# Two transformer-like blocks in one kernel: the pieces and sums of the modulation vectors issued in other units

## The chip, the core and the metric

The kernel runs on one core of a Trainium2 chip, as one program. Five engines work side by side, each through its own instructions in order: TensorE (PE; its weight loads are shown as PEld), VectorE (DVE), ScalarE (ACT), GpSimd (POOL) and SyncE (SP, which here only issues transfers). They wait for each other through semaphores. The metric is the device time in microseconds of one execution; lower is better.

## What is computed

The reference is one hybrid state-space and pooling block, followed by an mLSTM and attention block, each with a feed-forward part, on 512 tokens of 1024 features, all in fp32. What matters here is where the modulation vectors enter:

```python
mod = (jax.nn.silu(c) @ w_ada[i] + b_ada[i])[:, None, :]
shift_m, scale_m, gate_m, shift_f, scale_f, gate_f = jnp.split(mod, N_MOD, axis=-1)
h = rmsnorm(x, norm_mix_w[i]) * (1.0 + scale_m) + shift_m
x = x + gate_m * hybrid_mixer(h, ...)
h = rmsnorm(x, norm_mlp_w[i]) * (1.0 + scale_f) + shift_f
x = x + gate_f * (jnp.square(jax.nn.relu(h @ w_up[i])) @ w_down[i])
```

The second block makes six such vectors from `c_2` and `w_ada_2` in the same way. So there are 12 vectors of 1024 values, s = 0 to 11, each the product of a vector of 1024 values with a 1024 x 1024 matrix. Vectors 0 and 1 are needed at the very start, 2 at the end of the first mixer, 3 and 4 before the first feed-forward part, 5 in it, 6 and 7 before the second block's projections, 8 after its mixer, 9 and 10 before its feed-forward part, 11 at the very end.

## The kernel before

All large products are cut into 136 units of 2048 weight columns x 128 rows at most. The weights of a unit arrive in one transfer into `raw` (two buffers), ScalarE rounds them to `w_hi` (L937), GpSimd forms the rest `w_lo = raw - w_hi` in four instructions (L511), and TensorE does `project(u, 0)` and `project(u, 1)`, the two halves of the unit: 24 matmuls of 512 columns each, as three products (hi x hi, lo x hi, hi x lo) for each block (L642 and L646). The results go to four banks `main`, which ScalarE and VectorE empty in `evict`.

The units, by number: 0 DT; 1 to 26 the projections X0, X1, BC, Z0, Z1 of four groups with the state-space work of the group before, and the branch products Y0, Y1; 27 to 30 U (the pooling projections); 31, 32 Y0 and Y1 of the last group; 33 to 36 GS; 37 PW; 38 to 41 GP; 42 to 45 BP; 46 to 49 OUT; 50 to 57 UP and 58 to 65 DN (first half of the feed-forward part), 66 to 73 UP and 74 to 81 DN (second half); 82 to 97 the second block's mixer (KV to WO); 98 to 108 FU, 109 to 116 FD, 117 to 127 FU, 128 to 135 FD. The four DN (and FD) results take two units each, and only the second is emptied.

Everything else is a list of small steps that `plan_steps` hangs onto the units: `before` a unit, in its middle (`mid`, between the two halves) and at its `end`. Every engine walks the same lists in the same order and issues its own share of each step, so the place of a step in the lists is its place in the program order of every engine. Nothing is reordered later.

Two kinds of step make vectors 2 to 11. `ada_piece` p (80 of them, eight for each vector): ScalarE issues the transfer of the next piece's 512 KB (L1049), after waiting until VectorE has used the piece before this one (there are two buffers); VectorE waits for the transfer of this piece and adds `ada_raw * c` to `ada_acc`, 128 x 1024 (L1445; the first of a vector is the multiplication L1443). `ada_sum` s: TensorE adds the partitions of `ada_acc` with eight matmuls of one column into bank `auxB` (L670), after waiting for the last piece (`ada_ready`) and for the bank to be free; VectorE adds the bias (L1460) and forms the factor.

```python
for p in range(80):
    mid[1 + p].append(("ada_piece", p))
    if p % 8 == 7:
        end[1 + p].append(("ada_sum", p // 8 + 2))
```

So before, unit 1 + p has piece p in its middle, and the sums stand at the end of units 8, 16, 24, 32, 40, 48, 56, 64, 72 and 80. Bank `auxB` is also used by the state-space scores (L716), whose values VectorE turns into `decay` (L1543).

Of the kernel before, what the change touches and what calls it, by code (L numbers as in the profile page):

```python
# [167 lines left out]
    return out  # L168


def plan_steps(units):

    before, mid, end = ({u.n: [] for u in units} for _ in range(3))
    at = {}
    for u in units:
        at.setdefault(u.name, []).append(u.n)

    def find(name, g=0):
        return at[name][g]

    def square_sums(norm, units_of):

        for pair, n in enumerate(units_of[:-1]):
            mid[n + 1].append(("sumsq", (norm, pair)))
        return [("sumsq", (norm, KD // 2 - 1))]

    def all_sums(norm):
        return [("sumsq", (norm, pair)) for pair in range(KD // 2)]

    before[0] += all_sums(0) + [("norm", 0)]  # L190
    mid[find("X0")] += [("dt_turn", 0), ("dt_gates", 0)]
    mid[find("X1")] += [("dt_sums", 0)]
    for g in range(GROUPS):
        for t in range(4):
            (end, mid)[t % 2][find("X0", g) + (t + 1) // 2].append(("xs_turn", (g, t)))
        end[find("BC", g)] += [("silu", g)]
        end[find("Z0", g)] += [("b_turn", g)]
    for g in range(GROUPS):
        n = find("Z1", g)
        for i in range(TC):  # L200
            end[n + i].append(("ssd_scores", (g, i)))
            end[n + i + 1].append(("ssd_out", (g, i)))
            mid[n + i + 2].append(("ssd_turn", (g, i)))
    n = at["U"][3]
    for t in range(KD):
        (end, mid)[t % 2][n + (t + 1) // 2].append(("window", t))
    before[at["UP"][0]] += square_sums(1, at["OUT"]) + [("norm", 1)]
    before[at["KV"][0]] += square_sums(2, at["DN"][9::2]) + [("norm", 2)] + all_sums(3) + [("norm", 3)]
    mid[at["QA0"][0]] += [("rope_k", 0)]
    mid[at["GA"][0]] += [("rope_q", 0), ("rope_q", 1)]  # L210
    end[at["GA"][0]] += [("rope_q", 2), ("rope_q", 3), ("ml_gates", 0)]
    mid[at["QK"][1]] += [("ml_columns", 0)]
    for hd in range(MH):
        (end, mid)[hd % 2][at["QK"][3] + (hd + 1) // 2].append(("k_turn", hd))
    n = at["GA"][0]
    for q in range(2 * TC):
        end[n + q + 1].append(("att_out", q))
    for q in range(2 * TC):
        mid[n + q + 1].append(("att_turn", q))
        end[n + q].append(("att_scores", q))  # L220
    end[at["V1"][0]] += [("ml_scores", 0)]
    mid[at["O0"][0]] += [("ml_out", 0), ("ml_scores", 1)]
    end[at["O0"][0]] += [("ml_out", 1), ("ml_scores", 2)]
    mid[at["O1"][0]] += [("ml_out", 2), ("ml_scores", 3)]
    before[at["WO"][0]] += [("ml_out", 3)] + [("join", c) for c in range(TC)]
    before[at["FU"][0]] += square_sums(4, at["WO"]) + [("norm", 4)] + all_sums(5) + [("norm", 5)]
    last = square_sums(6, at["FD"][9::2]) + [("norm", 6)]
    for p in range(80):
        mid[1 + p].append(("ada_piece", p))
        if p % 8 == 7:  # L230
            end[1 + p].append(("ada_sum", p // 8 + 2))

    rank = ["silu", "b_turn", "ssd_out", "ssd_scores", "xs_turn", "ssd_turn"]
    for steps in (*mid.values(), *end.values()):
        steps.sort(key=lambda s: rank.index(s[0]) if s[0] in rank else len(rank))
    order = [s for u in units for s in before[u.n] + mid[u.n] + end[u.n]] + last
    return before, mid, end, last, order
# [18 lines left out]
def build(nc, stream, w_ada, w_ada2, x_in, params_in, consts_in, out):  # L256
    units = plan_units()
    before, mid, end, last, order = plan_steps(units)

    bank_use, used = {}, {b: 0 for b in "ABCD"}  # L260
# [1628 lines left out]
```

How the kernel before makes its waits and increments, by code:

```python
        @block.sync  # L460
        def _(sp):
            def load_unit(u):
                s = u.n % 2
                if u.n >= 2:
                    sp.wait_ge(lo_done, u.n - 1)
                k = u.kn * u.cols
                sp.dma_start(raw[:, s, 0:k], stream[u.n, :, 0:k]).then_inc(raw_in[s], 16)
            sp.dma_start(par[:, :], params_in).then_inc(par_in, 16)
            sp.dma_start(con[:, :], consts_in).then_inc(par_in, 16)
            sp.dma_start(x[:, :, :], x_in).then_inc(x_in_sem, 16)
            AHEAD = 4
            for s in (1, 0):
                load_unit(units[1 - s])
                for k in range(KD):
                    i = KD * (1 - s) + k - AHEAD
                    if i >= 0:
                        sp.wait_ge(first_in[i % KD], 16 * (i // KD + 1))
                    sp.dma_start(ada_first[:, KD * s + k, :],
                                 w_ada[P * k:P * (k + 1), ADA_COLS * s:ADA_COLS * (s + 1)]).then_inc(first_in[k], 16)
            for u in units:
                if u.name == "OUT" and u.tag == 2:
                    sp.wait_ge(mx_lo, KD)
                    sp.dma_start(x[:, :, :], x_in).then_inc(x_back, 16)
                if u.n >= 2:
                    load_unit(u)
            for k in range(KD):
                sp.wait_ge(x_ready, 5 * KD + k + 1)
                sp.dma_start(out[:, k, :], x[:, k, :]).then_inc(out_done, 16)
            sp.wait_ge(out_done, 16 * KD)
```

## Time and profile before

| | |
|---|---|
| median of 3 runs | 1956.31 us (1954.99 to 1957.58) |
| the profiled execution, its own time | 1956.86 us |
| its span in the trace | 1955.1 us |
| PE busy | 1740.2 us (89%) |
| DVE busy | 889.1 us (45%) |
| ACT busy | 624.0 us (32%) |
| POOL busy | 772.4 us (40%) |
| DVE L1445, the pieces 128x1024 | x70, 108.7 us, 1553 ns each |
| transfers of the pieces on ACT's queue | x80, 512 KB, 3.9 us to landing |
| transfers of the unit weights on SP's queue | x119, 1024 KB, 4.8 us to landing |
| chain that ended last, by engine | PE 65%, DVE 17%, ACT 6%, POOL 5% |

The span is the stretch that the trace covers; the execution's own time is 1.8 us longer. Matmuls are pipelined: one of 512 columns shows as about 395 ns but starts every 0.23 us, so a half of a unit (24) takes 5.5 us. In the rows, "x16" at a sum is eight matmuls and their eight weight loads. PEclk is the granted TensorE clock as a share of 2.4 GHz; 0.50 is its lower level, 1.2 GHz.

### The profile page before, as it was taken

To read this page: it belongs to the slowest core of one execution; us is meant where nothing else is said; L and a number is where in the kernel's file an instruction comes from. 1 tells how busy PE (TensorE), PEld (TensorE's weight loads), DVE (VectorE), ACT (ScalarE), POOL (GpSimd) and SP (SyncE) were. 2 spreads that over 40 slices of the span, in tenths; PEclk is the share of its full clock that TensorE was granted. 3 is DMA by queue.
4 is the path that set the end of the run, shared out by engine and by line. 5 is a ranking of instruction groups with operands and counts; after the bars stand their busy time and mean duration, and the time that the engine had idled before them with its cause. 6 is when DMAs were issued, how large, how long until landed. Compare 5 with 4: busy or idle time off the path is not lost.

```text
span 1955.1 us, 21087 instructions
## 1 busy us (share of the span) xinstructions
PE 1740.2 (89%) x7804; PEld 1394.1 (71%) x7804; DVE 889.1 (45%) x1292; ACT 624.0 (32%) x787; POOL 772.4 (40%) x634
## 2 busy tenths in 40 slices
PE   3898988989987999799999996978877699999995
PEld 1586877768776887588888883767766378788874
DVE  5557575664756324643224235453362643204324
ACT  2433233232322322332123213344323344324421
POOL 1253544444543445254444451322215144444441
PEclk7899999999998999899999996988898799999997
DMA  8232222223233435144434430211101122232221
GB/s 309 65 118 77 76 87 97 98 68 127 79 115 108 152 129 195 63 142 157 144 118 154 148 108 21 87 44 65 44 22 44 43 86 87 88 110 93 81 89 56
DMA packets 35236, 195.24 MB, mean 100 GB/s; under 512 B 3904, under 2 KB 4032, under 8 KB 19648
## 3 DMA queue, kind: packets, MB, share of 16 engines
q1 hardware_dynamic: 23616, 151.96, 21.4%
q10 hardware_dynamic: 11520, 41.95, 6.9%
q8 instruction: 63, 1.03, 0.2%
q14 instruction: 37, 0.30, 0.1%
HBM read 191.79 MB, written 2.10 MB: 99 GB/s over the span
## 4 chain that ended last, share of the span: by engine, by line
PE 65%; DVE 17%; ACT 6%; POOL 5%; issue 4%; DMA 2%; DVEq 0%; SPq 0%; ACTq 0%; POOLq 0%
PE main L646 50%; PE main L642 8%; POOL w_lo L511 5%; ACT w_hi L937 2%; DVE tmp L1280 2%; PE auxB L670 1%; DVE rstd L1480 1%; DMA raw<-stream 1%; DVE tmp L1420 1%; DVE h_lo L1510 1%; DVE ada_acc L1445 1%; DVE decay L1543 1%; DMA ada_first<-w_ada 1%; PE auxD L662 1%; DVE tmp L1305 1%
## 5 line engine op out<-in xcount | busy, mean ns | idle before, releaser
L511 POOL TENSOR_TENSOR w_lo<-raw,w_hi 128x512 fp32r<-128x512 f32 (+1 forms) x525 | 690.5, 1346 | 918.9 <-ACT w_hi L937 918.9
L646 PE MATMUL main<-h_hi,w_hi 128*128 128x512 f32 (+1 forms) x1144 | 460.5, 403 | 37.0 <-DVE h_lo L1510 16.4
L646 PE MATMUL main<-h_lo,w_hi 128*128 128x512 f32 (+1 forms) x1144 | 452.6, 396 | 0.0
L646 PE MATMUL main<-h_hi,w_lo 128*128 128x512 f32 (+1 forms) x1144 | 452.1, 395 | 0.0
L937 ACT ACTIVATE w_hi<-raw 128x2048 fp32r<-128x2048 f32 (+3 forms) x136 | 249.2, 1833 | 244.4 <-PE main L646 207.9
L646 PEld LDWEIGHTS main<-h_hi,w_hi 128*128 128x128 f32 (+1 forms) x1144 | 218.5, 191 | 101.1 <-issue 26.1
L646 PEld LDWEIGHTS main<-h_hi,w_lo 128*128 128x128 f32 (+1 forms) x1144 | 218.1, 191 | 48.2 <-issue 0.8
L646 PEld LDWEIGHTS main<-h_lo,w_hi 128*128 128x128 f32 (+1 forms) x1144 | 218.6, 191 | 42.9
L1420 DVE SCALAR_TENSOR_TENSOR tmp<-main,par,tmp 128x511 f32<-128x511 f32 x88 | 65.9, 749 | 190.3 <-ACT tmp L1026 188.8
L1445 DVE SCALAR_TENSOR_TENSOR ada_acc<-ada_raw,cs,ada_acc 128x1024 f32<-128x1024 f32 x70 | 108.7, 1553 | 22.0 <-DMA ada_raw<-w_ada 14.0
L642 PE MATMUL main<-w_hi,h_hi 128*128 128x512 f32 (+1 forms) x256 | 104.5, 408 | 9.6 <-DVE h_lo L1510 6.8
L642 PE MATMUL main<-w_hi,h_lo 128*128 128x512 f32 (+1 forms) x256 | 101.4, 396 | 0.0
L642 PE MATMUL main<-w_lo,h_hi 128*128 128x512 f32 (+1 forms) x256 | 101.2, 395 | 0.0
L646 PE MATMUL main<-f_hi,w_hi 128*128 128x512 f32 x256 | 101.1, 395 | 0.0
L646 PE MATMUL main<-f_lo,w_hi 128*128 128x512 f32 x256 | 100.9, 394 | 0.0
L646 PE MATMUL main<-f_hi,w_lo 128*128 128x512 f32 x256 | 100.9, 394 | 0.0
L1280 DVE SCALAR_TENSOR_TENSOR tmp<-main,half,tmp 128x511 f32<-128x511 f32 (+2 forms) x96 | 71.8, 748 | 29.5 <-ACT tmp L947 27.0
L646 PE MATMUL main<-g_hi,w_hi 128*128 128x512 f32 x176 | 69.7, 396 | 0.3
L646 PE MATMUL main<-g_hi,w_lo 128*128 128x512 f32 x176 | 69.5, 395 | 0.0
L646 PE MATMUL main<-g_lo,w_hi 128*128 128x512 f32 x176 | 69.5, 395 | 0.0
L1374 DVE TENSOR_TENSOR tmp<-tmp 128x512 f32<-128x512 f32 x32 | 24.3, 760 | 98.3 <-ACT f_hi L998 98.2
L642 PEld LDWEIGHTS main<-w_hi,h_hi 128*128 128x128 f32 x256 | 52.0, 203 | 22.8 <-issue 8.9
(308 smaller groups left out, 2437.0 us busy)
## 6 DMA issues: line engine op xcount, KB each, us to landing
raw<-stream SPq DMA_DIRECT2D x119, 1024.0 KB, 4.8
ada_raw<-w_ada ACTq DMA_DIRECT2D x80, 512.0 KB, 3.9
ada_first<-w_ada SPq DMA_DIRECT2D x16, 512.0 KB, 6.8
raw<-stream SPq DMA_DIRECT2D x8, 768.0 KB, 4.2
raw<-stream SPq DMA_DIRECT2D x8, 640.0 KB, 3.8
x<-x_in SPq DMA_DIRECT2D x2, 2048.0 KB, 10.4
out<-x SPq DMA_DIRECT2D x8, 256.0 KB, 2.0
con<-consts SPq DMA_DIRECT2D x1, 480.0 KB, 3.8
```

Of the source, the lines that this page charges most:

```text
L511: ins = nc.gpsimd.tensor_tensor(w_lo[:, s, a:b], raw[:, s, a:b], w_hi[:, s, a:b], ALU.subtract)
L642: ins = nc.tensor.matmul(bank[:, 0:u.cols], a[:, ka_, chunk(t)], w[:, k, :], start=start, stop=stop)
L646: ins = nc.tensor.matmul(bank[0:n, :], w[:, k, col:col + n], a[:, ka_, :], start=start, stop=stop)
L662: ins = nc.tensor.matmul(aux["D"][:, :], ones, tmp[:, k % 2, :], start=(k == 0), stop=(k == KD - 1))
L670: ins = nc.tensor.matmul(bank[:, t:t + 1], acc[:, chunk(t)], ones[:, 0:1], start=True, stop=True)
L937: run_act(w_hi[:, s, 0:k], raw[:, s, 0:k], ACT.Copy).then_inc(hi_done, 1)
L1280: ins = stt(acc[:, d:SEQ], bank[:, 0:SEQ - d], w[:, 3 - d:4 - d], acc[:, d:SEQ], ALU.mult, ALU.add)
L1305: stt(dst, tmp[:, 2 + cn % 2, :], 1.0, acc, ALU.add, ALU.mult).then_inc(conv_s, 1)
L1374: link(tt(tmp[:, 2 + n % 2, :], tmp[:, n % 2, :], tmp[:, n % 2, :], ALU.mult))
L1420: link(stt(acc[:, d:SEQ], bank[:, 0:SEQ - d], wt, acc[:, d:SEQ], ALU.mult, ALU.add))
L1445: link(stt(acc, src, c, acc, ALU.mult, ALU.add))
L1480: link(nc.vector.reciprocal(rstd[:, :], rstd[:, :]))
```

## The change

A function `ada_slots` gives each of the 80 pieces a unit and a place, and `plan_steps` uses it. A sum stands at the end of the unit in which the last of its eight pieces stands.

```diff
+def ada_slots(at):
+
+    both = (0, 1)
+    u0, up0, dn0 = at["U"][0], at["UP"][0], at["DN"][0]
+    up1, dn1, fu0 = at["UP"][8], at["DN"][8], at["FU"][0]
+    slots = [(n, 0) for n in range(u0 + 1, at["PW"][0] - 1)]
+    slots += [(n, s) for n in range(at["PW"][0] - 1, at["BP"][0]) for s in both]
+    slots += [(n, 0) for n in range(at["BP"][0], at["OUT"][0])]
+    slots += [(n, 0) for n in range(up0, dn0)]
+    slots += [(n, s) for n in range(dn0, up1) for s in both]
+    slots += [(n, s) for n in range(up1, dn1) for s in both]
+    slots += [(n, 0) for n in range(dn1, at["KV"][0])]
+    slots += [(n, 0) for n in range(fu0 + 1, fu0 + 9)]
+    assert len(slots) == 80
+    return slots
...
-    for p in range(80):
-        mid[1 + p].append(("ada_piece", p))
+    for p, (n, steps) in enumerate(ada_slots(at)):
+        (mid, end)[steps][n].append(("ada_piece", p))
         if p % 8 == 7:
-            end[1 + p].append(("ada_sum", p // 8 + 2))
+            end[n].append(("ada_sum", p // 8 + 2))
```

What follows from it, unit by unit: no piece in units 1 to 27; one in the middle of each of 28 to 35; two (middle and end) in each of 36 to 41; one in 42 to 45; none in 46 to 49; one in 50 to 57; two in each of 58 to 73; one in 74 to 81; one in 99 to 106. The sums s = 2 to 11 stand at the end of units 35, 39, 45, 57, 61, 65, 69, 73, 81 and 106. For s = 3, 6, 7, 8 and 9 the last piece is itself an `end` step, directly ahead of the sum; for the others it is the `mid` step of that unit.

The order of VectorE's instructions, in the middle of unit 8 (the BC projection of group 1), before:

```order
L1280 SCALAR_TENSOR_TENSOR tmp<-main,half,tmp 128x509
L1591 TENSOR_TENSOR y_turned<-auxA,par 128x512
L1597 TENSOR_TENSOR yt_lo<-y_turned,yt_hi 128x4x128
L1445 SCALAR_TENSOR_TENSOR ada_acc<-ada_raw,cs,ada_acc 128x1024
L1305 SCALAR_TENSOR_TENSOR bc<-tmp 128x512
L1280 SCALAR_TENSOR_TENSOR tmp<-main,half,tmp 128x511
```

and now (all lines of the changed kernel are 17 further on):

```order
L1297 SCALAR_TENSOR_TENSOR tmp<-main,half,tmp 128x509
L1608 TENSOR_TENSOR y_turned<-auxA,par 128x512
L1614 TENSOR_TENSOR yt_lo<-y_turned,yt_hi 128x4x128
L1322 SCALAR_TENSOR_TENSOR bc<-tmp 128x512
L1297 SCALAR_TENSOR_TENSOR tmp<-main,half,tmp 128x511
```

The piece is gone between the turned rows of the state-space result and the next convolution; this is so in each of the 27 units.

TensorE's order at the end of the same unit, before:

```order
L739 MATMUL auxD<-xdt,decay 128x64 x8
L710 MATMUL auxA<-bc 128x128
L716 MATMUL auxB<-con,dta 128x128 x4
L716 MATMUL auxC<-con,dta 128x128 x4
L670 MATMUL auxB<-con,ada_acc 128x1 x8
L642 MATMUL main<-w_hi,h_hi 128x512
```

and now:

```order
L756 MATMUL auxD<-xdt,decay 128x64 x8
L727 MATMUL auxA<-bc 128x128
L733 MATMUL auxB<-con,dta 128x128 x4
L733 MATMUL auxC<-con,dta 128x128 x4
L659 MATMUL main<-w_hi,h_hi 128x512
```

The sum that wanted `auxB` back from VectorE is gone between the scores and unit 9.

VectorE's order in unit 69 (an UP unit; `f_lo` is the second half of emptying one result), before:

```order
L1376 TENSOR_TENSOR f_lo<-tmp,f_hi 128x512
L1445 SCALAR_TENSOR_TENSOR ada_acc<-ada_raw,cs,ada_acc 128x1024
L1374 TENSOR_TENSOR tmp<-tmp 128x512
L1376 TENSOR_TENSOR f_lo<-tmp,f_hi 128x512
L1374 TENSOR_TENSOR tmp<-tmp 128x512
```

and now:

```order
L1393 TENSOR_TENSOR f_lo<-tmp,f_hi 128x512
L1462 SCALAR_TENSOR_TENSOR ada_acc<-ada_raw,cs,ada_acc 128x1024
L1391 TENSOR_TENSOR tmp<-tmp 128x512
L1393 TENSOR_TENSOR f_lo<-tmp,f_hi 128x512
L1462 SCALAR_TENSOR_TENSOR ada_acc<-ada_raw,cs,ada_acc 128x1024
L1477 TENSOR_TENSOR mod<-auxB,par 128x8
L1482 TENSOR_TENSOR mul<-mod,par 128x8
L1391 TENSOR_TENSOR tmp<-tmp 128x512
```

The last piece of the vector now stands behind the emptying of the unit's second result, and TensorE's sum, which stands directly behind the unit's last matmul, needs that piece.

## Rows read from the trace of the kernel before

**Rows 1.** Busy time of each engine in stretches; start:end, length, busy (x), PEclk, DMA.
```profile
133.00:200.00 67.00, 57.15 (x299) 47.43 (x298) 50.24 (x85) 26.21 (x35) 26.13 (x27) 0.96 0.21 72
830.00:1000.00 170.00, 170.00 (x756) 138.78 (x755) 49.84 (x56) 45.99 (x44) 79.02 (x60) 1.00 0.42 145
```

**Rows 2.** The chain that ended last, VectorE in units 1 to 26: start us, us, what.
```profile
74.25 0.68 DVE ada_acc L1443
...
141.94 2.19 DVE ada_acc L1445
...
144.35 0.69 DVE tmp L1305
...
499.16 1.30 DVE ada_acc L1445
```

**Rows 3.** TensorE's waits from 60 to 560 us: us in total, times, longest.
```profile
PE auxB L716 <- DVEq L1564: 14.3, 7, 3.6
PE auxB L695 <- DVE tmp L1305: 10.8, 8, 2.0
PE auxB L670 <- DVEq L1545: 2.8, 2, 2.0
```

**Rows 4.** TensorE in order of time, two sums: in brackets the idle time before.
```profile
197.04 2.62 PE L670 MATMUL auxB<-con,ada_acc 128*128 128x1 f32 x16 [1.97 <-DVEq L1545]
...
466.24 2.22 PE L670 MATMUL auxB<-con,ada_acc 128*128 128x1 f32 x16 [0.88 <-DVEq L1545]
```

**Rows 5.** The chain that ended last, at the three sums of that stretch.
```profile
199.66 8.11 PE main L642 x24
...
334.13 1.68 PE auxB L670 x16
335.82 11.01 PE main L642 x48
...
468.46 12.60 PE main L646 x48
```

**Rows 6.** TensorE, VectorE, GpSimd and ScalarE around the sum of unit 32, each in order of time.
```profile
590.72 3.54 PE L670 MATMUL auxB<-con,ada_acc 128*128 128x1 f32 x16 [6.47 <-DVEq L1453]
...
602.19 1.18 DVE L1340 SCALAR_TENSOR_TENSOR x<-tmp,x 128x512 f32<-128x512 f32 x1 [5.47 <-ACTq L972]
...
582.12 6.54 POOL L511 TENSOR_TENSOR w_lo<-raw,w_hi 128x512 fp32r<-128x512 f32 x4 [9.76 <-ACT w_hi L937]
...
595.83 1.89 ACT L937 ACTIVATE w_hi<-raw 128x2048 fp32r<-128x2048 f32 x1
```

**Rows 7.** TensorE's first matmul of unit 48, in order of time.
```profile
774.07 0.51 PE L646 MATMUL main<-p_hi,w_hi 128*128 128x512 f32 x1 [2.68 <-POOL w_lo L511]
```

**Rows 8.** The chain that ended last, unit 48.
```profile
774.07 13.01 PE main L646 x48
```

**Rows 9.** ScalarE and VectorE emptying the results of an UP unit, in order of time.
```profile
850.24 0.60 ACT L994 ACTIVATE tmp<-main 128x512 f32<-128x512 f32 x1 [4.09 <-PE main L646]
850.95 0.63 ACT L998 ACTIVATE f_hi<-tmp 128x512 fp32r<-128x512 f32 x1
...
852.46 0.69 DVE L1376 TENSOR_TENSOR f_lo<-tmp,f_hi 128x512 fp32r<-128x512 f32 x1
```

**Rows 10.** VectorE emptying the last DN unit, in order of time.
```profile
1178.47 0.75 DVE L1380 SCALAR_TENSOR_TENSOR x<-main,mod,x 128x512 f32<-128x512 f32 x1 [4.85 <-PE main L646]
```

**Rows 11.** The chain that ended last, two FU units that are two units apart.
```profile
1608.43 11.22 PE main L646 x48
...
1630.64 11.24 PE main L646 x48
```

**Rows 12.** GpSimd's rest of the weights in FU and in GS, and a piece in GS.
```profile
1603.34 5.04 POOL L511 TENSOR_TENSOR w_lo<-raw,w_hi 128x512 fp32r<-128x512 f32 x4 [6.27 <-ACT w_hi L937]
...
629.08 5.51 POOL L511 TENSOR_TENSOR w_lo<-raw,w_hi 128x512 fp32r<-128x512 f32 x4 [5.78 <-ACT w_hi L937]
...
633.70 1.98 DVE L1445 SCALAR_TENSOR_TENSOR ada_acc<-ada_raw,cs,ada_acc 128x1024 f32<-128x1024 f32 x1 [0.25 <-DVE x L1340]
```

## The prediction

> **What bounds the kernel now.** I read the table of busy time by stretch first, then the chain of work that ended last, then TensorE's waits, and last the engines in order of time around each sum. The stretches show two regimes. From unit 33 to unit 81 TensorE is never idle for long and its clock is full [rows 1]: what lengthens its own row of instructions lengthens the kernel, and VectorE, busy 50 of 170 us, has room. In the state-space stretch, units 1 to 26, the clock is a little down and TensorE waits, always for VectorE: 14.3 us for the bank that the scores go to, 10.8 us for convolved tiles, 2.8 us at the sums themselves [rows 3]. There the chain runs for long pieces over VectorE, and it passes through ten of the pieces that the change takes out [rows 2]. So the change takes VectorE work from where TensorE waits for it and puts it where VectorE is idle. The question is what TensorE's part of it, the sums, costs at its new places.
>
> **The pieces taken from units 1 to 27.** Ten of the 27 lie on the chain: one multiplication of 0.68 us, one piece of 2.19 us, and eight of 1.30 us, of which the last is shown [rows 2]. That is 13.3 us. Behind a piece the next instruction starts 0.2 us after its end (144.13 to 144.35 us [rows 2]), which goes too; I count 0.16 us each, 1.6 us. Sum 14.9 us. TensorE's waits cover it: it can only move forward by its own idle time, which is over 30 us here [rows 3]. The other 17 pieces lie beside other work and count nothing.
>
> **The sums taken from units 8, 16 and 24.** At unit 8 TensorE idles 1.97 us until VectorE gives the bank back, then does the sum in 2.62 us [rows 4], and the next 24 matmuls take 8.11 us where 24 take 5.5 us at the full clock (half of 11.01 us) [rows 5]: 1.97 + 2.62 + 2.61 = 7.2 us. At unit 16 it is the bare 1.68 us [rows 5]. At unit 24 it is 0.88 + 2.22 us [rows 4] and 12.60 us for 48 matmuls instead of 11.2 us [rows 5, 11]: 4.5 us. Together 13.4 us. The slow matmuls behind other waits in this stretch should become fewer as well; I add 2 us, and take 1.3 us off for waits that are shorter than the piece ahead of them. State-space stretch: 14.9 + 13.4 + 2 - 1.3 = 29 us gained. Bounds: 14.9 + 6.1 (idle and sums without any clock) = 20 us with only two thirds of the pieces effective 16 us at the low end, and 35 us if every slow matmul goes.
>
> **The sum taken from unit 32.** TensorE waits 6.47 us for the last piece and sums in 3.54 us [rows 6]. Without it unit 33 is held only by its weights, ready at 582.12 + 6.54 = 588.66 us [rows 6], and its first half is through about 7.2 us later, at 595.9 us. ScalarE, in order, rounds weights until 595.83 + 1.89 = 597.7 us [rows 6] and needs 0.6 us for the tile, so VectorE's L1340 starts at 598.4 us instead of 602.19 us, for which it had been idle for 5.47 us [rows 6]: 3.8 us gained (between 0 and 5.5 us).
>
> **Unit 45 and the OUT units.** The sum of unit 45 finds its piece ready and takes 1.7 us. But unit 48 now starts 2.68 us late, for weights that are transferred behind the reload of x [rows 7], and then takes 13.01 us instead of 11.2 us [rows 8, 11]. The two units between cover 1.7 us of that idle time with the sum; the transfer loses the competition of two pieces (512 KB each), so the rest of the idle time goes and the slow clock with it: 2.68 + 1.8 - 1.7 = 2.8 us gained (0 to 4.5 us).
>
> **The other sums.** Removed from units 40, 48, 56, 64, 72 and 80: six of 1.7 us, at a full clock as in unit 16 [rows 5]. Added: eight of 1.7 us (units 35, 39, 57, 61, 65, 69, 73, 106), and the one of unit 81, where TensorE would idle but VectorE does the bias ahead of the norm's additions: about 1.5 us later. (8 - 6) x 1.7 + 1.5 = 4.9 us lost.
>
> **A new wait at five sums.** Where the last piece is an end step, it stands behind the emptying of the unit's second result, which can only start when TensorE has ended the unit; and TensorE's next instruction is the sum. The whole tail becomes TensorE's idle time. In an UP unit: TensorE ends at 850.22 us, ScalarE's L994 and L998 run to 851.58 us, VectorE's L1374 and L1376 to 853.15 us, and a piece of 1.3 us [rows 2] ends at 854.45 us [rows 9]. With the semaphore that is 4.3 us, at units 69 and 73: 8.6 us. In a DN unit only VectorE's L1380 stands ahead: 0.1 + 0.75 us [rows 10], 0.2 us to the next instruction and 1.3 us [rows 2]: with the semaphore 2.4 us, at units 61 and 65: 4.8 us. At unit 39 (GP) VectorE empties nothing and is ahead; the transfer, issued half a unit (5.5 us) earlier, lands in 3.9 us, so 0 (up to 1.5 us). Behind the waiting sum stands the whole next unit. Sum 13.4 us; the bounds are 11 and 16 us, since each part has its row.
>
> **The clock behind them.** Matmuls were slow after 2.68 us of idle time (13.01 for 11.2 us, 1.8 us lost [rows 7, 8]) and after 6.47 us of it, where the sum took 3.54 instead of 1.68 us [rows 5, 6] and the 24 behind it 7.2 instead of 5.5 us: 3.5 us. I take 3.5 us at units 69 and 73 and 1.7 us at 61 and 65: 10.4 us lost (4 to 14 us). "The default state is throttled, and activity releases the throttle", says the Trainium skill (TensorE: Matmul & The Clock Gate, What's actually happening); by that rule a wait is paid for twice, and the rows above show it so.
>
> **Pieces in FU.** Eight units get one. Their pace is a near tie: two units later TensorE starts 22.2 us later [rows 11], and the loop from one unit's end over ScalarE and GpSimd to the start of the next but one is as long as TensorE's own 10.9 us of a unit. In GS the piece ran while GpSimd formed w_lo: 1.98 us for the piece, 5.51 instead of 5.04 us for GpSimd [rows 12]. 0.47 us in every second unit, four times: 1.9 us lost (0 to 5 us). In the pair stretches the same delay falls into slack: there GpSimd is done about 2 us ahead of TensorE.
> By the Trainium skill (SBUF — State Buffer, Who interferes with whom) a VectorE instruction with two SBUF inputs and a GpSimd one that reads SBUF exclude each other for a whole instruction. By that rule GpSimd could lose 1.3 us each time and FU four times that, 5.2 us in place of 1.9 us; the row shows 0.47 us.
>
> **Transfers.** Each piece takes its 512 KB along on ScalarE's queue. In the pair stretches two of them and a weight transfer fall into a unit of 11 us, with the weights issued more than a unit before they are wanted; nothing is lost to them. SP's and GpSimd's own lists are not touched.
>
> **The sum.** Gained: 29.0 + 3.8 + 2.8 = 35.6 us. Lost: 4.9 + 13.4 + 10.4 + 1.9 = 30.6 us. Net 5 us gained. Against the profiled execution's 1956.9 us that is 1951.9 us; the runs' median, 1956.3 us, is the same within 0.03%. I say 1952 us.
>
> **Rivals.**
> 1. The stalls stay cheap: the new idle times of 2.4 us at units 61 and 65 leave the clock full, and at 69 and 73 it costs half, while the state-space stretch gives all it can. For it: waits of 2.0 us in that stretch [rows 3] are often followed by quick matmuls. Against: the 2.68 us of unit 48 were not [rows 7, 8]. Then 35 + 3.8 + 2.8 - 4.9 - 13.4 - 4 - 1.9 = 17 us gained: 1940 us. 0.2.
> 2. The chain in the state-space stretch is not VectorE's alone: with the pieces gone ScalarE or TensorE ends last at once, and only two thirds of the pieces and none of the extra clock come back: 18 us instead of 29. For it: TensorE shows busy for 57 of 67 us from 133 us on [rows 1]. Against: its idle time ahead of each piece's place is larger than the piece. The stalls at 61, 65, 69 and 73 then decide, with 13.4 + 10.4 us: 30.6 - 24.6 = 6 us lost, 1963 us, slower. It decides from a gain in the state-space stretch of under 24 us. 0.2.
> 3. GpSimd is held off for whole pieces: 5.2 us in FU in place of 1.9 us, and up to 0.5 us in each of units 66 to 73, where two pieces fall on one w_lo: 3.3 + 4 us more, 1959 us. For it, the skill's rule; against, rows 12. 0.1.
> The change does what its words say: no piece or sum is left in units 1 to 27.
>
> **Chances and range.** My forecast's case, net gain of 0 to 11 us, has 0.5. One measurement of this kernel can tell about 0.2% (3.9 us) from no change, so faster means under 1952.4 us. Half of the main case and a little more lies there (0.27), and with rival 1 it makes 0.47 faster; rival 2 and a part of rival 3 make 0.21 slower; the rest, 0.32, is within 0.2%. The range reaches to both sides: 1941 to 1963 us. The likeliest case's own range is 1946 to 1957 us.
>
> **What would show it.** In the profile after: no L1462 between 60 and 540 us, and unit 27 reached some 29 us earlier; unit 9 directly behind the scores, with a full clock; idle time of TensorE before its sums (L687) of about 4.3 us twice and 2.4 us twice, with low-clock stretches behind; no idle time before unit 48; FU units 11.3 us apart instead of 11.1. The prediction is wrong if the state-space stretch gains under 24 us, if the five stalls are not there, or if w_lo is late in units 66 to 73.

## The result

The changed kernel took 1965.44 us (median of 4 runs, 1963.74 to 1968.45) beside 1956.85 us for the kernel before on the same chip (4 runs): ratio 1.0042, 95% interval 1.0029 to 1.0055. It is slower by about 8 us, where 5 us faster was forecast, and it lies outside the range. The profiled execution took 1965.99 us, with a span of 1964.2 us. One execution of all that follow, 2573 us at a granted clock of 0.64 where the others have 0.93 to 0.95 (experiment 8), is left out of every number.

| | before | after |
|---|---|---|
| PE busy | 1740.2 us | 1744.2 us (89%) |
| DVE busy | 889.1 us | 902.9 us (46%) |
| POOL busy | 772.4 us | 786.0 us (40%) |
| DVE, the pieces | 1553 ns each | L1462 x70, 109.6 us, 1566 ns each |
| POOL w_lo | 690.5 us, 1346 ns each | L528 x525, 707.6 us, 1379 ns each |

Two signs stand on the profile's page: w_lo is 33 ns longer per instruction, and one kind of matmul now waits mostly for it.

```profile
L663 PE MATMUL main<-h_hi,w_hi 128*128 128x512 f32 (+1 forms) x1144 | 464.4, 406 | 47.5 <-POOL w_lo L528 20.2
```

The chain of waits of the changed kernel gives landmarks at which the two executions can be laid side by side (start us, us, what):

```profile
528.41 16.81 PE main L663 x72
...
600.42 13.56 PE main L663 x48
...
805.42 76.46 PE main L663 x336
...
1220.84 17.78 PE main L659 x102
...
1591.97 11.20 PE main L663 x48
1615.14 11.20 PE main L663 x48
...
1704.72 46.48 PE main L663 x198
```

The same landmarks of the kernel before are 550.66, 623.36, 828.14, 1214.85, 1586.26 and 1694.79 us. The difference grows or shrinks by stretch (before minus after, positive is gained):

| stretch | forecast | profiled executions |
|---|---|---|
| start and state-space, to unit 27 | +29.0 | +22.25 (22.8 without the start) |
| units 27 to 49 | +6.6 | +0.5 |
| units 50 to 81 | -27.0 | -28.7 |
| mixer, units 82 to 97 | 0 | +0.3 |
| FU | -3.6 | -4.2 |
| the rest | 0 | +0.8 |

(6.6 is 3.8 for unit 32 and 2.8 for OUT; the sums of units 35, 39, 40 and 48 cancel. 27.0 is 13.4 + 10.4 for the waits and 3.2 for sums; 3.6 is 1.9 and the sum of vector 11.) So the losses came nearly as forecast, and the gains fell 13 us short. Of that, half is missing in the state-space stretch and half between units 27 and 49.

In the state-space stretch the sums and the pieces can be told apart by laying the two traces side by side. The last scores of unit 8, directly ahead of the place of the sum, are in the kernel before and in the changed one, in order of time:

```profile
193.38 1.69 PE L716 MATMUL auxC<-con,dta 128*128 128x128 f32 x8
```

```profile
191.15 1.70 PE L733 MATMUL auxC<-con,dta 128*128 128x128 f32 x8
```

There the changed kernel is 2.2 us ahead. The second half of unit 9 starts at 208.21 us before and here, in the chain of waits, at 198.76 us, 9.4 us ahead:

```profile
198.76 5.50 PE main L659 x24
```

So the sum of unit 8 gave 7.2 us. Read in the same way, the sum of unit 16 gave 1.7 us (from 12.9 to 14.6 us ahead) and that of unit 24 4.5 us (from 16.3 to 20.8). Together that is the 13.4 us of the forecast, term by term. For the pieces and the clock 9.4 us are left, where 14.9 + 2 - 1.3 = 15.6 us stood.

The five end-piece sums of the changed kernel, from the same chain; what answers to [rows 5, 6] are these:

```profile
659.72 1.92 PE auxB L687 x16
...
931.24 1.92 PE auxB L687 x16
933.15 46.47 PE main L663 x192
982.22 1.92 PE auxB L687 x16
984.14 45.29 PE main L663 x192
1033.85 3.55 PE auxB L687 x16
1037.40 46.09 PE main L663 x192
1087.90 3.55 PE auxB L687 x16
1091.45 92.29 PE main L663 x384
```

And what TensorE waited for in front of one sum of a DN unit and one of an UP unit, with VectorE ahead of the second, in order of time (idle time in brackets):

```profile
931.24 1.92 PE L687 MATMUL auxB<-con,ada_acc 128*128 128x1 f32 x16 [2.62 <-DVEq L1470]
...
1030.83 0.69 DVE L1391 TENSOR_TENSOR tmp<-tmp 128x512 f32<-128x512 f32 x1 [1.06 <-ACT f_hi L1015]
1031.66 0.69 DVE L1393 TENSOR_TENSOR f_lo<-tmp,f_hi 128x512 fp32r<-128x512 f32 x1
1032.28 1.28 DVE L1462 SCALAR_TENSOR_TENSOR ada_acc<-ada_raw,cs,ada_acc 128x1024 f32<-128x1024 f32 x1
1033.85 3.55 PE L687 MATMUL auxB<-con,ada_acc 128*128 128x1 f32 x16 [4.43 <-DVEq L1470]
```

The reader sees the queue of the forecast step by step: emptying, then the piece, then TensorE. The sum behind 4.43 us of idle time takes 3.55 us instead of 1.68; the granted clock (PEclk, the third number from the end) is then 0.51 in the mean of these ten microseconds, the lower level of 1.2 GHz:

```profile
1032.00:1042.00 10.00, 8.15 (x27) 7.21 (x28) 2.35 (x4) 0.60 (x1) 5.68 (x4) 0.51 0.40 153
```

Four such waits cost 2 x (2.62 + 4.43) = 14.1 us idle and 2 x (0.24 + 1.87) = 4.2 us in the sums. At the full clock 192 matmuls take 44.9 us in four DN units and 43.7 in four UP units, and 384 take 89.4; the rows above have 1.6 + 1.6 + 2.4 + 2.9 = 8.5 us more. Together 26.8 us. Of the sums' 4.2 us, the 0.24 us at each DN unit came at the full clock (PEclk 1.00 from 931.24 to 933.10 us).

### The profile page after: what moved, and what is told of

It reads as the page before. It is cut to its first block, busy times and chain, and to the rows that moved or that the text cites. A ratio compares the mean times of both kernels' runs of the same rounds, so it can differ in the third digit from the quotient of the medians.

```text
span 1964.2 us, 21087 instructions
## 1 busy us (share of the span) xinstructions
PE 1744.2 (89%) x7804; PEld 1396.8 (71%) x7804; DVE 902.9 (46%) x1292; ACT 624.2 (32%) x787; POOL 786.0 (40%) x634
## 4 chain that ended last, share of the span: by engine, by line
PE 67%; DVE 15%; ACT 6%; POOL 5%; issue 5%; DMA 1%; DVEq 0%; SPq 0%; ACTq 0%; POOLq 0%
PE main L663 52%; PE main L659 8%; POOL w_lo L528 5%; ACT w_hi L954 2%; DVE tmp L1297 2%; PE auxB L687 1%; DVE rstd L1497 1%; DVE h_lo L1527 1%; DVE tmp L1437 1%; DVE decay L1560 1%; DMA ada_first<-w_ada 1%; PE auxD L821 1%; DVE x L1512 1%; DVE ysum L1511 1%; PE auxC L733 1%
## 5 line engine op out<-in xcount | busy, mean ns | idle before, releaser
L528 POOL TENSOR_TENSOR w_lo<-raw,w_hi 128x512 fp32r<-128x512 f32 (+1 forms) x525 | 707.6, 1379 | 935.5 <-ACT w_hi L954 935.5
L1462 DVE SCALAR_TENSOR_TENSOR ada_acc<-ada_raw,cs,ada_acc 128x1024 f32<-128x1024 f32 x70 | 109.6, 1566 | 35.9 <-DMA ada_raw<-w_ada 29.3
L1391 DVE TENSOR_TENSOR tmp<-tmp 128x512 f32<-128x512 f32 x32 | 29.6, 926 | 88.5 <-ACT f_hi L1015 88.5
```

Source lines behind the costliest of these rows:

```text
L528: ins = nc.gpsimd.tensor_tensor(w_lo[:, s, a:b], raw[:, s, a:b], w_hi[:, s, a:b], ALU.subtract)
L1391: link(tt(tmp[:, 2 + n % 2, :], tmp[:, n % 2, :], tmp[:, n % 2, :], ALU.mult))
L1462: link(stt(acc, src, c, acc, ALU.mult, ALU.add))
```

## The experiments

Ratios are to the kernel before, run on the same chip in turn; on other chips the kernel before had medians of 1957.6 to 1960.2 us, so only ratios are compared, and a ratio of 0.001 is 2 us. Traces are compared by stretch.

### 1. The five sums half a unit later

```diff
-        if p % 8 == 7:
+        if p % 8 == 7 and steps:
+            mid[n + 1].append(("ada_sum", p // 8 + 2))
+        elif p % 8 == 7:
             end[n].append(("ada_sum", p // 8 + 2))
```

> The changed kernel, but the five sums (vectors 3, 6, 7, 8, 9) whose last piece is an end step stand in the middle of the next unit, ahead of that unit's own piece; every piece stays where it is. Theory A, the waits: TensorE's idle time ahead of the five sums (0, 2.62, 2.6, 4.43 and 4.4 us in the trace of the changed kernel, 14.1 us together) and the slow matmuls behind four of them (1.6 + 1.8 + 2.6 + 2.9 = 8.9 us) both go: 1965.4 - 23.0 = 1942 us, and no idle time before any L687 in units 61 to 74. Rival B, the two pieces in a unit: what costs units 58 to 73 their time is the second piece and its transfer of 512 KB, not the place of the sum; then it stays at 1965 us and the idle time appears elsewhere. Rival C, the idle time goes and the clock stays low for another reason: 1965.4 - 14.1 = 1951 us.

Measured: 1939.05 us, ratio 0.9892 (0.9874 to 0.9909). Against the changed kernel's 1.0042 that is 29 us gained; theory A said 23. It had left out that the sums themselves run slow (4.2 us). Units 50 to 81 take 388.5 us (805.71 to 1194.23) instead of 415.4: 26.9 us less, which is the 26.8 us added up above. No sum in units 61 to 74 has idle time ahead of it. The pieces and their transfers had stayed, so B falls, and C with it. In this version's chain of waits:

```profile
1026.36 1.68 PE auxB L689 x16
1028.03 43.80 PE main L665 x192
```

### 2. Only the two sums of UP units later

The edit is shown against experiment 1.

```diff
-        if p % 8 == 7 and steps:
+        if p % 8 == 7 and steps and n >= at["UP"][8]:
```

> The changed kernel with only the two sums of the UP units (vectors 8 and 9, units 69 and 73) in the middle of the next unit; those of units 39, 61 and 65 stay behind their end piece. It splits the 29 us that the first run of this study gained on the changed kernel (ratio 0.9892 against 1.0042). Theory A, each stall is paid for by itself: idle time 4.43 + 4.4 us, the sums at half speed 2 x 1.87 us, slow matmuls behind them 2.6 + 2.9 us, 18.1 us together: 1965.4 - 18 = 1947 us, ratio 0.995, and the two DN units keep 2.62 + 2.6 + 2 x 0.24 + 1.6 + 1.8 = 9.1 us. Rival: what the stalls cost is mostly the clock, and it is lost by the first of them for the rest of the stretch; then less than 12 us come back, ratio above 0.998.

Measured: 1951.14 us, ratio 0.9960 (0.9947 to 0.9972), 16 us less than the changed kernel where 18 were expected; so the rival's 12 us or less are too few. Experiment 1 gained 13 us beyond it, where 9.1 us were expected for the two DN units. The traces decide that: units 50 to 81 take 398.1 us here (805.84 to 1203.90), 17.4 us less than in the changed kernel and 9.5 us more than in experiment 1. So each stall is paid for by itself, and the rest of the 13 us is the scatter of two ratios.

### 3. Only VectorE's pieces away from the state-space stretch

The kernel before; `w` is the number of columns that `add_piece` works on.

```diff
-                add_piece(s, k, ada_raw[:, p % 2, :])
+                add_piece(s, k, ada_raw[:, p % 2, :], 8 if 0 < p < 27 else ADA_COLS)
```

> The kernel before, with VectorE's work of pieces 1 to 26 (units 2 to 27) cut from 128x1024 to 128x8; their transfers, their places and all the sums stay. Their vectors are not formed. It tells what the pieces alone are worth in the state-space stretch. The prediction's step: ten pieces of the chain with what is behind them, 14.9 us, so 1956.9 - 14.9 = 1942 us. Theory A from the two traces: the chain that VectorE is on starts anew at TensorE's own tile in each unit, so a piece that goes is paid only where VectorE had no idle time before its next tile; the whole stretch gained 22.8 us, of which the sums should have 13.4: 9.4 us, so 1947.5 us.

Measured: 1952.33 us, ratio 0.9957 (0.9940 to 0.9975): 8.4 us, between 4.9 and 11.7. Theory A's 9.4 us is inside. The forecast's 14.9 us is outside, but the experiment does not test it fairly: a piece cut to 128x8 still takes 0.23 us, and 1.14 us in unit 6. At the nine accumulating pieces of the chain that takes 9.4 us of work away and not 14.0. What whole pieces were worth is read from the changed kernel, in the result above and in experiments 5 and 6.

### 4. Only TensorE's sums away from it

The kernel before; on VectorE `mod` is formed from the bias alone.

```diff
             def ada_sum(s, n):
+                if s in (2, 3, 4):
+                    return
                 bank, full = take(("ada_sum", s), 0)
```

> The kernel before, without TensorE's part of the sums of vectors 2, 3 and 4 (units 8, 16 and 24: 24 matmuls of one column and the three waits for the bank); VectorE's short instruction stays with the bias alone, and all the pieces stay. Three vectors are not formed. It tells what the sums alone are worth. The prediction's step: 7.2 + 1.7 + 4.5 = 13.4 us, so 1943.5 us. Rival: with VectorE's pieces still there, the idle time ahead of the sums of units 8 and 24 (1.97 and 0.88 us) only moves to the next tile and the slow clock stays with it; then 2.6 + 1.7 + 2.2 = 6.5 us, 1950.4 us.

Measured: 1948.39 us, ratio 0.9938 (0.9919 to 0.9957): 12.1 us (8.4 to 15.8). The trace shows the terms in place: the second half of unit 9 starts at 200.79 us, 7.4 us earlier than before, and the 24 matmuls behind the scores take 5.48 us (8.11 in [rows 5]). The forecast's 13.4 us for the sums stands, as in the two traces above; the rival's 6.5 us does not.

### 5 and 6. The nine pieces of the chain, and the other seventeen

The kernel before; experiment 6 has the other seventeen of p = 1 to 26 in place of these.

```diff
-                add_piece(s, k, ada_raw[:, p % 2, :])
+                add_piece(s, k, ada_raw[:, p % 2, :],
+                          8 if p in (5, 6, 7, 11, 12, 18, 19, 20, 25) else ADA_COLS)
```

> The kernel before, with VectorE's work cut to 128x8 in the nine accumulating pieces that lie on the chain in the state-space stretch (units 6, 7, 8, 12, 13, 19, 20, 21 and 26) and in no other; their vectors are not formed. The prediction's step: these pieces with what is behind them are worth their length, 2.19 + 8 x 1.30 + 9 x 0.16 = 14.0 us: 1942.9 us beside 1956.9, ratio 0.9928. Theory A: behind seven of them VectorE then waits for TensorE's own tile, so they are worth 0.2 to 0.6 us each where that is so; with the 8.4 us that all 26 gave as the most: 5 us, ratio 0.9975.

> The kernel before, with VectorE's work cut to 128x8 in the other seventeen accumulating pieces of units 2 to 27, those that are not on the chain. The prediction's step: they lie beside other work and count nothing, ratio 1.000. Theory A, the same. Rival: the chain passes them by in one profile only, and the stretch is a near tie between engines; then they carry some of the 8.4 us that all 26 gave: 3 us, ratio 0.9985.

Measured: the nine 1952.57 us, ratio 0.9966 (0.9951 to 0.9980), 6.7 us; the others 1958.24 us, ratio 0.9991 (0.9978 to 1.0005), no difference that can be told. So the chain had picked the right pieces. Of the 9.4 us of work that the cut took from them (they still run 0.23 us each, 1.14 us in unit 6), 6.7 us came back (3.9 to 9.6). VectorE in unit 8 shows where some of it stays. With the nine pieces cut, in order of time:

```profile
181.11 0.23 DVE L1446 SCALAR_TENSOR_TENSOR ada_acc<-ada_raw,cs,ada_acc 128x8 f32<-128x8 f32 x1
181.84 0.69 DVE L1305 SCALAR_TENSOR_TENSOR bc<-tmp 128x512 f32<-128x512 f32 x1 [0.51 <-PE main L646]
182.74 2.32 DVE L1280 SCALAR_TENSOR_TENSOR tmp<-main,half,tmp 128x511 f32<-128x511 f32 x3 [0.20 <-ACT tmp L947]
```

The same place in the kernel before:

```profile
184.83 1.28 DVE L1445 SCALAR_TENSOR_TENSOR ada_acc<-ada_raw,cs,ada_acc 128x1024 f32<-128x1024 f32 x1
186.44 0.69 DVE L1305 SCALAR_TENSOR_TENSOR bc<-tmp 128x512 f32<-128x512 f32 x1 [0.32 <-DVE ada_acc L1445]
187.05 2.31 DVE L1280 SCALAR_TENSOR_TENSOR tmp<-main,half,tmp 128x511 f32<-128x511 f32 x3
```

From the start of the piece to the start of the next convolution it is 2.22 us before and 1.63 us here: 1.05 us of work is gone and 0.6 us of time. VectorE now stands idle for 0.51 us until TensorE has ended its tile. It is so at four of the nine places, units 6, 7, 8 and 21, and not at seven, as theory A had it.

The changed kernel shows the same for whole pieces. Take unit 21; before, in order of time:

```profile
418.36 0.69 DVE L1597 TENSOR_TENSOR yt_lo<-y_turned,yt_hi 128x512 fp32r<-128x512 f32 x1 [1.05 <-ACT yt_hi L1137]
419.19 1.28 DVE L1445 SCALAR_TENSOR_TENSOR ada_acc<-ada_raw,cs,ada_acc 128x1024 f32<-128x1024 f32 x1
420.71 0.69 DVE L1305 SCALAR_TENSOR_TENSOR tmp<-tmp 128x512 f32<-128x512 f32 x1 [0.23 <-DVE ada_acc L1445]
```

From the end of the instruction ahead of the piece to the start of the one behind it, 1.66 us passed (419.05 to 420.71). In the changed kernel nothing stands between the two, and the idle time in brackets is all that is left; units 6, 7, 8, 20 and 21:

```profile
142.94 0.69 DVE L1322 SCALAR_TENSOR_TENSOR tmp<-tmp 128x512 f32<-128x512 f32 x1 [2.17 <-PE main L663]
...
162.32 0.69 DVE L1322 SCALAR_TENSOR_TENSOR tmp<-tmp 128x512 f32<-128x512 f32 x1 [0.51 <-PE main L663]
...
183.91 0.69 DVE L1322 SCALAR_TENSOR_TENSOR bc<-tmp 128x512 f32<-128x512 f32 x1 [0.88 <-PE main L663]
...
381.11 0.69 DVE L1322 SCALAR_TENSOR_TENSOR tmp<-tmp 128x512 f32<-128x512 f32 x1 [0.23 <-DVE yt_lo L1614]
...
402.89 0.69 DVE L1322 SCALAR_TENSOR_TENSOR tmp<-tmp 128x512 f32<-128x512 f32 x1 [1.27 <-PE main L663]
```

In unit 20 VectorE goes on after 0.23 us, and the piece was worth 1.66 - 0.23 = 1.43 us, its length and a gap; so it was in units 12, 13, 19 and 26. In unit 21 VectorE has to wait 1.27 us for TensorE's tile, and the piece was worth 0.4 us. In units 6, 7 and 8 it was worth 0.5, 1.15 and 0.9 us. The nine together are worth 10.1 us where they stood, not 14.0.

### 7. The pieces twice

The kernel before.

```diff
                 add_piece(s, k, ada_raw[:, p % 2, :])
+                if 0 < p < 27:
+                    add_piece(s, k, ada_raw[:, p % 2, :])
```

> The kernel before, with VectorE's accumulation of pieces 1 to 26 done twice in a row (their vectors come out wrong); transfers, places and sums as before. With the pieces cut to almost nothing this stretch gave 8 us. Theory A, the knee: VectorE was just late at those tiles, so taking a piece away uncovers at once TensorE's own tile, while adding one counts in full at the ten pieces of the chain and at others that join it: 10 x 1.45 = 14.5 us at least, 26 x 1.45 = 38 us at most; I say 20 us, 1977 us beside 1956.9. Rival, linear: a piece is worth the same on both sides, 8 us, 1965 us.

Measured: 1980.92 us, ratio 1.0117 (1.0098 to 1.0137): 23 us slower, where taking them away gave 8. The linear rival falls. TensorE's waits between 60 and 600 us here, and then from 60 to 560 us in experiment 3 (us in total, times, longest), show the bank of the scores on one side of the bend:

```profile
PE auxB L716 <- DVEq L1566: 20.3, 7, 3.6
PE auxB L695 <- DVE tmp L1305: 11.1, 8, 2.0
```

```profile
PE auxB L695 <- DVE tmp L1305: 10.3, 8, 2.0
PE auxB L716 <- DVEq L1565: 8.0, 7, 2.6
```

The wait for the bank was 14.3 us before [rows 3], is 20.3 with the work doubled and 8.0 with it cut (6.1 in the changed kernel, where the sums that share the bank are gone too). So 6.3 of the 8.4 us of experiment 3 are found here. The other wait was 10.8 us and is 11.1, 10.3 and 10.1: it hardly knows the pieces at all. Behind TensorE's own tile stand ScalarE, three convolution steps and the last step `L1305`, and TensorE waits for the end of that row. A doubled piece costs its whole length: at each of the nine places VectorE's next instruction comes 1.3 to 1.6 us later, 12.1 us together, and the rest of the 23 us came at other places, whose pieces had given nothing when they were taken away (experiment 6). One wait is new, 2.4 us for w_lo, so a small part goes over GpSimd.

### 8. w_lo of unit 34 away

The changed kernel.

```diff
                     b = min(k, a + LO_PIECE)
+                    if u.n == 34:
+                        b = a + 8
```

> The changed kernel, with GpSimd's w_lo of unit 34 cut from four instructions of 128x512 to four of 128x8; everything else stays. The product of unit 34 is not formed rightly. It asks where the 3.8 us of unit 32 went. Theory A, the collision: in the changed kernel VectorE's window sums come earlier and fall on this w_lo (575.47 to 581.89 us), where its copies of one to four columns take up to 1.1 us and one addition 1.38 us, in place of 0.17 and 0.68; without it the stretch from VectorE's 576.02 us to ScalarE's rounding at 592.06 us, 16.0 us, shrinks to the 12.8 us of before and 0.5 us for a longer piece, 13.3 us, and unit 35 begins 2.7 us earlier: 1965.4 - 2.7 = 1963 us. Rival: unit 35 is held by something else (the weights' transfer, GpSimd's own next w_lo), and nothing comes back: 1965 us, with the stretch shorter and TensorE's wait no shorter.

First, VectorE and GpSimd in the changed kernel, in order of time:

```profile
576.02 1.28 DVE L1357 SCALAR_TENSOR_TENSOR x<-tmp,x 128x512 f32<-128x512 f32 x1 [1.71 <-ACTq L989]
...
577.61 1.38 DVE L1632 TENSOR_TENSOR tmp<-xs_tok 128x511 f32<-128x511 f32 x1
579.03 1.14 DVE L1631 COPY tmp<-tmp 128x2 f32<-128x2 f32 x1
...
575.47 6.42 POOL L528 TENSOR_TENSOR w_lo<-raw,w_hi 128x512 fp32r<-128x512 f32 x4 [9.04 <-ACT w_hi L954]
```

With the w_lo cut:

```profile
577.56 0.69 DVE L1359 SCALAR_TENSOR_TENSOR x<-tmp,x 128x512 f32<-128x512 f32 x1 [1.71 <-ACTq L991]
...
578.56 0.68 DVE L1634 TENSOR_TENSOR tmp<-xs_tok 128x511 f32<-128x511 f32 x1
579.27 0.17 DVE L1633 COPY tmp<-tmp 128x2 f32<-128x2 f32 x1
```

A copy of two columns takes 1.14 us beside GpSimd's work and 0.17 us without it. From the start of L1357 to the rounding for unit 35 it was 12.79 us before (602.19 to 614.98), is 16.04 us in the changed kernel (576.02 to 592.06) and 12.82 us here (577.56 to 590.38). From the same start to the start of unit 35 it was 21.2 us before, is 24.4 us in the changed kernel (576.02 to 600.42) and 21.2 us here (577.56 to 598.76). So the collision held unit 35 up by 3.2 us, and the rival falls.

Unit 35 itself starts only 1.7 us earlier, because VectorE arrives 1.5 us later than in the changed kernel, and that has nothing to do with w_lo. In both kernels TensorE stands idle for 2.78 us ahead of unit 27, and in both unit 27 begins at the same time. But here its first 72 matmuls take 18.41 us instead of 16.81. Busy time and PEclk (third from the end), here and then in the changed kernel:

```profile
528.00:532.00 4.00, 3.65 (x11) 2.95 (x12) 0.00 (x0) 0.00 (x1) 4.00 (x5) 0.71 0.60 221
```

```profile
528.00:532.00 4.00, 3.59 (x16) 2.96 (x17) 0.00 (x0) 0.06 (x1) 4.00 (x4) 1.00 0.66 209
```

Of the thirteen profiled executions with this wait, five kept the full clock behind it and eight did not (18.3 to 19.6 us). A difference of 1.6 us between two traces of this stretch is therefore no sign of an edit.

In whole time it is 1963.65 us (median of eight), ratio 1.0032 (1.0019 to 1.0046), 2 us less than the changed kernel. This interval and the changed kernel's overlap, so the 3.2 us are shown in the trace and not in whole time.

"Whoever issues first gets the shared pair for the whole instruction; the other fully blocks", says the Trainium skill of VectorE's copies and GpSimd (SBUF — State Buffer, Who interferes with whom). The trace agrees in kind: a copy that works for 0.17 us lasts 1.14 us, less than one of GpSimd's four instructions, 1.6 us (6.42 us for four).

### 9. No pieces' work in FU

The changed kernel.

```diff
-                add_piece(s, k, ada_raw[:, p % 2, :])
+                add_piece(s, k, ada_raw[:, p % 2, :], 8 if p > 72 else ADA_COLS)
```

> The changed kernel, with VectorE's work of the seven accumulating pieces in units 100 to 106 cut from 128x1024 to 128x8; transfers, places and the sum of vector 11 stay. That vector is not formed. It tells what pieces cost beside GpSimd's rest of the weights in the FU units. The prediction's step: 0.47 us in every second unit, 1.9 us in all, so 1965.4 - 1.9 = 1963.5 us. Theory A from the two traces: two units took 23.16 us where they took 22.2 us, and w_lo 6.02 us where it took 5.04: 0.97 us in every second unit, 3.9 us, so 1961.5 us, and w_lo back at 5.04 us. Rival: the transfers of the pieces are what holds the weights up; then nothing comes back, 1965.4 us.

Measured: 1964.86 us, ratio 1.0025 (1.0015 to 1.0035), 3 us less, though the two intervals overlap. GpSimd in FU, in the changed kernel and then here, in order of time:

```profile
1609.07 6.01 POOL L528 TENSOR_TENSOR w_lo<-raw,w_hi 128x512 fp32r<-128x512 f32 x4 [5.71 <-ACT w_hi L954]
```

```profile
1609.37 5.05 POOL L528 TENSOR_TENSOR w_lo<-raw,w_hi 128x512 fp32r<-128x512 f32 x4 [6.75 <-ACT w_hi L954]
```

Two units take 23.17 us with the pieces and 22.22 us without, three times over: 2.9 us. The forecast had four times 0.47 us, 1.9 us. Transfers, which had stayed, cost nothing.

### 10 to 12. Towards a better order

Version 10 joins experiment 1 with pieces out of FU: UP units 50 to 57 take two pieces each, and all later ones move forward by eight.

```diff
-    slots += [(n, 0) for n in range(up0, dn0)]
+    slots += [(n, s) for n in range(up0, dn0) for s in both]
...
-    slots += [(n, 0) for n in range(fu0 + 1, fu0 + 9)]
```

> The changed kernel with two edits: a sum whose last piece is an end step stands in the middle of the next unit, as in the first run of this study; and no piece stands in FU: each of the UP units 50 to 57 has two instead of one, and all later ones move forward by eight places (the sum of vector 11 stands at unit 81). Theory A: the FU units fall back to 22.2 us for two, 3 x 0.96 = 2.9 us less than the first run of the study, whose ratio to the kernel before was 0.9892: ratio 0.9877, or 1933 us beside 1956.9. Rival B: the eight pieces cost as much in units 50 to 57 as in FU, since VectorE and GpSimd share the same memory there too: ratio 0.989. Rival C: the second transfer per unit holds up the weights of units 50 to 57: above 0.990.

Measured: 1936.34 us, ratio 0.9891 (0.9877 to 0.9906): no better than experiment 1 by more than the interval. In the traces FU takes 108.5 us instead of 112.8. Units 50 to 81 take 390.9 us instead of 388.5, of which 1.7 are the sum of vector 11: so the eight pieces cost 0.6 us there at most, and rival B's number came without its reason. The mixer took 373.7 instead of 371.2 us; it took 374 us in experiments 2 and 4 too, with the same steps in it, so this is scatter of that stretch, and its cause is open.

Version 11 is version 10 with every sum in the middle of the next unit.

```diff
-        if p % 8 == 7 and steps:
+        if p % 8 == 7:
             mid[n + 1].append(("ada_sum", p // 8 + 2))
-        elif p % 8 == 7:
-            end[n].append(("ada_sum", p // 8 + 2))
```

> The kernel of the run before last, but every sum stands in the middle of the unit after its last piece (also where that piece is itself in the middle). Theory A: the sum of vector 4, which TensorE had to wait for at unit 45 (0.6 us of idle time, 0.24 us for the sum, 1.6 us of slow matmuls behind it) costs its 1.7 us only, and nothing else changes: 2.4 us less than that run, ratio 0.9865, or 1930.5 us beside 1956.9. Rival: TensorE's first halves of units are when VectorE forms the norm's squares, and the later sums of vectors 2 and 4 hold up the OUT units: no gain or 1 us lost, ratio 0.988.

Measured: 1936.50 us, ratio 0.9890 (0.9874 to 0.9907). From unit 35 to UP the trace shows 202.7 us instead of 204.5 us in version 10, and no idle time stands ahead of the sum of vector 4 any more; in whole time it can't be told.

Version 12 is version 10 with pieces from unit 32 on instead of 28, and two in each of units 42 to 45.

```diff
-    slots = [(n, 0) for n in range(u0 + 1, at["PW"][0] - 1)]
+    slots = [(n, 0) for n in range(u0 + 5, at["PW"][0] - 1)]
...
-    slots += [(n, 0) for n in range(at["BP"][0], at["OUT"][0])]
+    slots += [(n, s) for n in range(at["BP"][0], at["OUT"][0]) for s in both]
```

> The layout without pieces in FU and with the sums later (ratio 0.9891 when it ran), with a third edit: the pieces begin in unit 32 instead of 28, and units 42 to 45 have two each instead of one. Theory A: in units 28 to 31 VectorE forms the window sums that ScalarE and then TensorE wait for, and a piece of 1.3 us lies between two of them four times; about half of it is on the path: 2 to 3 us gained, ratio 0.988. Rival: TensorE is held by GpSimd's weights there anyway (7.3 us at unit 35), and the additional transfers in units 42 to 45 push the weights of the OUT units: 2 to 4 us lost, ratio 0.991.

Measured: 1932.08 us (1931.17 to 1935.36), ratio 0.9860 (0.9840 to 0.9881). It has the lowest median, 27 us below the kernel before, though its interval touches that of version 10 (0.9877 to 0.9906). In the chain of waits:

```profile
529.28 16.83 PE main L664 x72
...
599.40 40.99 PE main L664 x168
...
800.58 38.37 PE main L664 x168
```

Unit 27 to unit 35 takes 70.1 us, beside 72.0 in the changed kernel, which also kept its clock in unit 27, and 73.6 in version 10, which did not: like for like 1.9 us less. From there to UP it is 201.2 us, beside 204.5 in version 10 and 202.7 in version 11, whose sum of vector 4 does not stall either. The rival's late OUT weights don't appear.

## Why the prediction was wrong

- **State-space stretch, the pieces: the step that failed.** 14.9 us were forecast, and 15.6 with the clock and the short waits; 9.4 us came. The nine accumulating pieces of the chain were worth 10.1 us where they stood, for 14.0: their whole length in five units, and 2.9 us for 6.7 in units 6, 7, 8 and 21. I took TensorE's total idle time as proof that it could move forward by each piece ("over 30 us"; [rows 3] add up to 27.9, and with its other waits it was 43). But each of its waits is for a row of work that begins at its own last tile; in those four units VectorE was late for that tile by less than the piece was long. Taking the piece away gave the lateness, and the rest became VectorE's idle time. This was rival 2, which I gave 0.2, and argued against with that same idle time. That the other seventeen pieces count nothing held (experiment 6).
- **State-space stretch, the sums.** 13.4 us forecast, 13.4 us by the two traces, and 12.1 us (8.4 to 15.8) with the sums alone away: it held.
- **Unit 32.** VectorE's L1357 came at 576.02 us, 3.9 us earlier than before relative to unit 27: the step held up to there. Of these, 3.2 us were then lost again, as VectorE arrived while GpSimd worked on w_lo, and its copies waited (experiment 8). Of the 3.8 us forecast, 0.7 us came. I had looked at who released whom at this place, and not at what ran beside the moved work.
- **Unit 45 and OUT.** Unit 48's idle time and slow matmuls went, as forecast (4.5 us). The sum of unit 45 did not find its piece ready: 0.60 us idle, 1.92 us, then 46.47 us for 192 matmuls instead of 44.9. It costs 4.1 us instead of 1.7, and nearly all the gain of 2.8 us with it. These two terms, 6.6 us forecast and 0.5 us measured, are the other half of what is missing.
- **The other sums.** 3.2 us forecast in units 50 to 81. Two more of them stand there, 3.4 us, and TensorE's tail to KV was 1.0 us shorter.
- **The new wait.** 13.4 us forecast, 14.1 us measured: 4.43 us for 4.3, 2.62 us for 2.4, none at unit 39. It held.
- **The clock behind it.** 10.4 us forecast, 12.7 us measured (4.2 in the sums, 0.5 of it at the full clock, and 8.5 behind them). Right in kind, a fifth too small: the UP units cost 4.3 and 4.8 us where 3.5 us stood, the DN units 1.8 each for 1.7. The row that I read 3.5 us from, unit 32, had 6.47 us of idle time [rows 6], so the length of the wait alone does not set the price. The 2.78 us ahead of unit 27 show it too: nothing was lost behind them in five executions and 1.6 us or more in eight (experiment 8).
- **FU.** 1.9 us forecast, 2.9 us measured. The term was 0.96 us for two units instead of 0.47. That lies between the forecast's 0.47 and the 1.3 us of rival 3. The row came from GS [rows 12], where the piece starts at 633.70 us and w_lo ends at 634.59 us, so that a part of the piece fell outside it.

Of the three signs by which the prediction would be wrong, one came true: the state-space stretch gained 22.3 us, under 24. The stalls were there as forecast, and w_lo was not late in units 66 to 73 (TensorE waits for it 0.5 us in all between units 50 and 81). Rival 2's 1963 us lies near the 1965.4 us, in part by luck: it had the stretch at 18 us, too low, and did not know of the 6 us missing between units 27 and 49. In the forecast's low bound, 14.9 + 6.1 is 21 and not 20 us; nothing rests on it.

The losses were sized within 3 us. The gains were read from a chain that ran before the change, and fell short by 13 us.

## What to carry to other kernels

A step on the chain of waits is worth at most its length, and no more than its lateness: before counting it, find when the input of the instruction behind it is ready, and count only up to there. A cut step is not a removed one; subtract what is left of it. If a doubled step costs much more than a removed one gives, the work stands at that bend. Never put a step that TensorE needs directly behind one that can only start when TensorE ends; half a unit of distance was worth 27 us here. And when work moves earlier, look at what it will run beside, not only at what it waited for.

## What was unexpected of the hardware

- VectorE's shortest instructions suffer most beside GpSimd: a copy of 128x2 took 1.14 us instead of 0.17, an addition of 128x511 1.38 instead of 0.68 (experiment 8).
- In FU the pieces of 1.3 us lengthened GpSimd's w_lo from 5.05 to 6.01 us in each unit, and TensorE's pace by 0.96 us in every second one (experiment 9).
- Behind 4.43 us of idle time TensorE had the lower clock for longer (4.3 and 4.8 us lost) than was read from the 6.47 us of [rows 6] (3.5 us).
- Ahead of unit 27 TensorE was idle for 2.78 us in thirteen executions. In five of them the clock stayed full, in eight it fell, and that cost 1.6 us or more (experiment 8).
